# Attention steps at every second break between weight matmuls

### Which function is being tuned?

```python
def first_block(x, ...):
    for i in range(DEPTH):                       # 2
        hn = rmsnorm(x, attn_norm[i])
        if i % 2 == 0:
            x = x + mixer_dilated(hn, a_w_qkv[j], ...)   # q, k, v for 3 groups, 16 heads of 64
        else:
            x = x + mixer_moba(hn, b_w_qkv[j], ...)      # 256 tokens: one block, causal softmax
        x = x + conv_ffn(rmsnorm(x, ffn_norm[i]), ...)
    return x

def second_block(x, ...):
    proj = rms_norm(x, attn_norm) @ w_in
    y_dn = gated_deltanet_branch(...)
    y_swa = sliding_window_branch(...)           # 8 heads of 64, window 128
    merged = gates[:, :, 0] * (y_dn @ w_branch_dn) + gates[:, :, 1] * (y_swa @ w_branch_swa)
    x = x + merged @ w_out
    x = x + (silu(h2 @ w_gate) * (h2 @ w_up)) @ w_down
    return x
```

### Which lines change?

`pump` counts beats, and takes an attention step at every second beat only, or always when called with `attend` (which `wide` now passes as `alone`, in place of a further `attend`). The items of mixer A take one step instead of two; the weighting stands ahead of the scores at even steps and behind the turn at odd ones. In the other attentions the scores stand ahead of the turn. The two turns of a unit's queries and keys are put into one break, at an odd beat.

```diff
-    def pump(self, prepare=True):
-        while self.loq:
-            try:
-                next(self.loq[0])
-                break
-            except StopIteration:
-                self.loq.popleft()
+    def pump(self, prepare=True, attend=False):
+
+        self.beat += 1
+        if attend or self.beat % 2 == 0:
+            self.attend()
         for g in list(self.hiq):
...
-                self.pump(not last or not tt + hf)
-                if alone:
-                    self.attend()
+                self.pump(not last or not tt + hf, alone)
...
-            if a.halves:
-                if i < n:
-                    self.add("scores", a, base + i)
-                if 1 <= i <= n:
-                    self.add("weigh", a, base + i - 1)
-                yield
+            if a.halves and 1 <= i <= n and i % 2 == 0:
+                self.add("weigh", a, base + i - 1)
+            if i < n:
+                self.add("scores", a, base + i)
             if lag <= i < n + lag:
                 k = base + i - lag
                 self.add("turn", a, k, self.pt((a.name, "turn", k)))
             if a.halves:
+                if i <= n and i % 2:
+                    self.add("weigh", a, base + i - 1)
                 if i < n:
                     self.add("exps", a, base + i)
             else:
                 if 1 <= i <= n:
                     self.add("exps", a, base + i - 1)
-                if i < n:
-                    self.add("scores", a, base + i)
...
+                while self.beat % 2 == 0:
+                    yield
                 for tt in range(2):
                     self.add("qk_turn", a, n, tt, self.pt((a.name, "qk", n, tt)))
                     turned.append((n, tt))
                     assert turned == sorted(turned)
-                    yield
```

More of the change, by code:

```diff
@@ L242, in __init__ @@
         self.hiq, self.loq, self.late = deque(), deque(), deque()
-        self.split_up_to = 0
+        self.split_up_to = self.beat = 0
         self.slot = 0
```

### Where does the old version spend its time?

The page is one execution under the profiler, slowest core; times in us unless marked ns, Lnnn a source line. Parts: engine busy times, 40 slices in busy tenths (PEclk is TensorE's granted clock), DMA queues, the critical chain, the costliest instruction groups (busy, mean ns, idle before and its releaser), DMA issues.

```text
span 1226.0 us, 18008 instructions
## 1 busy us (share of the span) xinstructions
PE 1185.9 (97%) x7066; PEld 977.5 (80%) x7066; DVE 865.5 (71%) x1506; ACT 705.8 (58%) x1179; POOL 180.3 (15%) x250
## 2 busy tenths in 40 slices
PE   7999999999999999998899999999989999999998
PEld 5887778777888888875688888888867787888887
DVE  6588747875797778785578887877776377655654
ACT  6555565565765566576476565676763345654542
POOL 2073306350000000251110000011024000000000
PEclk9999999999999999999999999999999999999999
DMA  7743435432464554643337544463343133565551
GB/s 275 270 172 122 154 108 202 138 104 69 172 212 174 198 206 172 216 138 103 104 104 292 203 177 173 174 225 138 104 138 105 69 137 138 207 205 177 188 185 69
DMA packets 28579, 199.76 MB, mean 163 GB/s; under 512 B 3200, under 2 KB 3216, under 8 KB 5200
## 3 DMA queue, kind: packets, MB, share of 16 engines
q1 hardware_dynamic: 27504, 194.03, 45.1%
q0 software_dynamic: 848, 4.29, 0.9%
q10 hardware_dynamic: 144, 0.30, 0.1%
HBM read 195.99 MB, written 2.62 MB: 162 GB/s over the span
## 4 chain that ended last, share of the span: by engine, by line
PE 87%; DVE 5%; ACT 4%; issue 2%; POOL 1%; DMA 1%; POOLq 0%; SPq 0%; DVEq 0%; ACTq 0%
PE ps L2109 27%; PE ps L2142 20%; PE ps L2271 17%; PE ps L2275 9%; PE ps L2127 2%; PE ps L2216 2%; PE ps L2200 1%; PE ps L2175 1%; DVE wl L1640 1%; PE ps L2353 1%; PE ps L2162 1%; ACT wh L1371 1%; PE ps L2190 1%; POOL small L1216 1%; ACT arena L1427 1%
## 5 line engine op out<-in xcount | busy, mean ns | idle before, releaser
L1640 DVE TENSOR_TENSOR wl<-raw,wh 128x1024 fp32r<-128x1024 f32 (+1 forms) x366 | 437.6, 1224 | 48.1 <-ACT wh L1371 48.1
L1371 ACT ACTIVATE wh<-raw 128x1024 fp32r<-128x1024 f32 (+1 forms) x366 | 373.3, 1049 | 104.9 <-PE ps L2109 62.4
L2109 PE MATMUL ps<-wh,XX 128*128 128x512 f32 (+1 forms) x1056 | 282.0, 400 | 1.4 <-ACT XX L1387 0.8
L2271 PE MATMUL ps<-XX,wh 128*128 128x512 f32 x960 | 239.9, 392 | 0.0
L2109 PEld LDWEIGHTS ps<-wh,XX 128*128 128x128 f32 x1056 | 188.6, 189 | 41.2 <-issue 4.9
L2271 PEld LDWEIGHTS ps<-XX,wh 128*128 128x128 f32 x960 | 174.1, 189 | 32.1
L1216 POOL TENSOR_TENSOR small<-small,keep 128x8 f32<-128x8 f32 (+3 forms) x52 | 76.9, 1487 | 767.5 <-DVE small L1653 446.0
L2109 PE MATMUL ps<-wl,XX 128*128 128x512 f32 (+1 forms) x528 | 141.5, 390 | 1.7 <-DVE wl L1640 1.6
L2275 PEld LDWEIGHTS ps<-XX,wl 128*128 128x128 f32 x960 | 130.7, 190 | 11.3 <-DVE wl L1640 2.1
L2275 PE MATMUL ps<-XX,wl 128*128 128x256 f32 x960 | 134.2, 283 | 1.2 <-DVE wl L1640 1.2
L2142 PE MATMUL ps<-wh,HH 128*128 128x512 f32 x392 | 124.4, 399 | 0.3 <-ACT HH L1443 0.3
(11 more groups left out here) (231 smaller groups left out, 1192.4 us busy)
## 6 DMA issues: line engine op xcount, KB each, us to landing
raw<-in_w SPq DMA_DIRECT2D x181, 1024.0 KB, 4.9
scr<-arena POOLq DMA_DIRECT2D x1, 1536.0 KB, 9.2
raw<-in_w SPq DMA_DIRECT2D x2, 528.0 KB, 3.9
x<-in_xr SPq DMA_DIRECT2D x2, 512.0 KB, 6.1
x<-in_x SPq DMA_DIRECT2D x2, 512.0 KB, 8.1
arena<-scr POOLq DMA_DIRECT2D x1, 1024.0 KB, 10.3
out<-x SPq DMA_DIRECT2D x4, 256.0 KB, 2.0
arena<-in_c POOLq DMA_DIRECT2D x1, 716.0 KB, 4.4
```

The source lines that it names most:

```text
L1371: s.activation(K.wh[n % RING][:, o], K.raw[n % RAW][:, o], ACT.Copy).then_inc(S["hi"], 1)
L1640: v.tensor_tensor(K.wl[n % RING][:, o], K.raw[n % RAW][:, o], K.wh[n % RING][:, o].bitcast(F32), ALU.subtract).then_inc(S["lo"], 1)
L2109: e = pe.matmul(o, xa[:, 4 * si + j, t], wt[:, j, :], start=i == 0 and si == 0, stop=i == 11 and si == 1, skip_group_check=True)
L2271: e = pe.matmul(K.bank[b], h[:, k, cols], K.XX[:, k], start=k == 0, stop=False, skip_group_check=True)
```

### What were the times without the change?

| what | value |
|---|---|
| median of 3 runs | 1231.02 us (1228.06 to 1231.5) |
| profiled execution, its own time | 1227.92 us |
| its span | 1226.0 us |
| TensorE matmul busy | 1185.9 us (97%) |
| TensorE weight load busy | 977.5 us (80%) |
| VectorE busy | 865.5 us (71%) |
| ScalarE busy | 705.8 us (58%) |
| GpSimd busy | 180.3 us (15%) |
| chain that ended last | PE 87%, DVE 5%, ACT 4%, issue 2%, POOL 1%, DMA 1% |

### What did the forecast say?

TensorE, busy 97% of the span, was taken to bound the kernel. Plus 8 (mixer B), minus 3 (mixer A) and minus 3 (band attention) gave about plus 2 to 3 us on 1231: 1234 us, range 1224 to 1245.

### Did it help?

Change in run time: +1.1%.

The changed kernel takes 1244.24 us (median of 4 runs, 1243.73 to 1244.65) against 1231.07 us before (1228.06 to 1231.5). The ratio is 1.0112, with a 95% interval of 1.0087 to 1.0137: slower by 13.2 us, or 1.1%.

A forecast was written before the change was run, and what follows sets the result against it.

The forecast's parts named there:

- The loss in mixer B: Mixer B: attention at half rate leaves steps without weight matmuls beside them; net plus 8 us.
- 15 new minus 7 old: Mixer B: new pauses of 6 to 10 us for group 3, 5 for group 2, 2 for group 1; some 7 go.
- The gain in the band attention: Third block: at half rate about 4 us of turns' waits for VectorE go, later end costs about 1; minus 3.
- The gain in mixer A: Mixer A: some 36 breaks saved at 0.11 us, about 4 us, of which 3 counted.
- The paired turns: A unit's two turns share one break, counted among some 36 saved breaks; no separate size given.
- The way to the other side: Bare mixer B steps cost only what crowded ones do, other gains remain: 1224 us; faster given 0.27.

### Why was the prediction right or wrong?

The main cause of the 13.2 us is the halved pace of mixer B's attention. An item there had taken one step and one break; it now waits for every second break, and gets one step instead of two behind each quarter of the lone output matmuls. The groups no longer fit among the weight matmuls and end in stretches in which TensorE has nothing else to do. The kernel before with this part of the change alone took 1242.36 us (plus 11.2), and mixer B in it 181.7 us instead of 167.5; the changed kernel with this part alone taken back took 1234.30 us instead of 1244.24.

The forecast was 1234 us, slower with a chance of 0.45, range 1224 to 1245. The time, 1244.24, lies in the range and on the forecast side, but 10 us above the likeliest case. By stages the forecast was plus 8 in mixer B, minus 3 in mixer A and minus 3 in the third block; the profiled executions show plus 14.9, minus 2.8 and plus 3.5. The direction was right for the reason that was given. The misses in mixer B (6.9 us) and in the third block (6.5 us) point the same way; that the time still lies in the range, by 0.8 us, is luck in part. Term by term:

- The loss in mixer B, "net plus 8". The mechanism was right: group 1 ends bare (without weight matmuls in between) behind the first output matmul, half of group 2 behind the second, group 3 within the border. The forecast growth of the waits, 15 new minus 7 old, came out in sum: TensorE's waits in mixer B rose from 9.3 to 17.0 us, by 7.7. Its parts came out less well: 5.4 us for group 3 (forecast 6 to 10), 5.2 for group 2 (5) and 5.4 for group 1 (2), of which 4.0 are turns of the last unit's queries and keys that wait for GpSimd, which the forecast did not have. What failed is the term's size, for it counted waits only and put the slower clock behind them at nothing. Measured is plus 14.9: behind the waits the granted clock was 0.50, its 1.2 GHz level, and the same 795 matmuls kept TensorE busy 165.1 us instead of 158.0. With matmuls that nothing reads put into the waits, which held the clock at 1.00, mixer B took 176.4 us instead of 182.4. The clock is thus worth about 6 us here. The kernel before already had a stretch at 0.76 behind a wait of 2.66 us, from which this could have been read.
- The gain in the band attention, whose waits, about 4 us, "should go" at half the rate. Wrong in sign. The waits of its steps were 4.5 us before and 4.1 after, and the third block became 3.5 us longer instead of 3 shorter. With the band attention at its old pace again (mixer B's taken back in both) the third block went from 273.9 to 270.3 us, so the pace is the cause. Of these 3.6 us, 3.0 are the same 1930 matmuls keeping TensorE busy 259.4 us instead of 262.4: at half pace a stretch at the start of the delta rule runs at a clock of 0.62, at the old pace it runs at 1.00. The wait of 2.9 us ahead of that stretch is hardly longer than the one of 2.5 us at the old pace, but a second one of 1.0 us now ends 3.4 us behind it, where at the old pace the two lay 7.7 us apart. What moves them together is open. The exponentials also alternate more often with the SiLU of the convolution, so that ScalarE loads its table 17 times instead of 11 in roughly the first 180 us of the block, 1.28 us each; whether that delays VectorE's results was not tried by itself.
- The gain in mixer A, 3 us from 36 breaks saved. Right in size: 2.8 us less up to the first feed-forward part. The way there was off, so the size is luck in part: 18 breaks fewer were counted in the trace, not 36, so that at 0.11 us each they make 2 us (TensorE's busy time fell by 1.2), and the waits of the attention's stretch fell from 4.0 to 2.6 us, where the forecast had them growing.
- The paired turns were counted as a gain of saved breaks only. In mixer B at its old pace they cost: with that pace back, mixer B took 172.2 us, and with the two turns of a unit in separate breaks as well 168.6, the kernel 1228.41 us instead of 1234.30. That is 0.25% under the kernel before by the medians (interval 0.12% to 0.38%), but only 0.5 us by the quickest runs of each (1227.75 and 1228.23), and in mixer B the two wait alike.
- The way to the other side, that bare steps "cost only what the crowded ones cost today", did not happen: the last group takes 14 us from its first scores to the next weight matmul with nothing in between, and took 14 us before with four quarters of weight matmuls inside. The forecast counted five there.

One thing stays open. Mixer B's loss at half pace is 14.2 us in the kernel before and 10.3 us when it is taken back in the changed one; by the medians of the whole kernel the two are 11.2 and 9.9 us, so the gap is smaller than the single profiles make it. What there is of it goes with the pairing of the turns. With the pairing the items' waits, turns and PVs together, are 7.8 us instead of 5.7 at the old pace; why, when the groups merely start at other breaks, was not taken apart.

### What carries over to other kernels?

Where small dependent steps ride between large matmuls, count how many breaks there are against how many the steps need: at half the pace the tail falls behind the last large matmul and has nothing to hide behind. A forecast of new TensorE pauses has to look for slower matmuls behind them; in mixer B these took 7.1 us beside 7.7 us of added waits. Not every pause brings them: one of 3.12 us, in mixer B at its old pace, had a clock of 1.00 in the 7 us behind it. A rate that suits one stage (mixer A, whose items had taken two steps) should not be made global for stages whose items took one.

### What did the runs show of the hardware?

- Work that nothing reads, put into TensorE's waits, shortened the kernel by 7.6 us (1244.24 to 1236.65) with 59 more TensorE instructions in mixer B, as the granted clock stayed at 1.00 there. Too much of it (5.35 us of work in place of a wait of 2.73) made it slower than without, 1247.55 us.
- One fp32 matmul of 128x256 in this filler appears in the trace as two instructions of 0.22 us, so a row's count is not always the program's.
- Where ScalarE goes from exponentials to the SiLU and back, a table load stands in between each time, 1.28 us in the timeline after (L1422 exponential, L1541 SiLU, L1429 a copy, which comes without a load):

```profile
886.58 1.28 ACT L1541 ACT_TABLE_LOAD   x1
887.88 0.63 ACT L1541 ACTIVATE arena<-arena 128x512 f32<-128x512 f32 x1
888.41 0.47 ACT L1429 ACTIVATE arena<-ps 128x384 f32<-128x384 f32 x1
888.91 1.28 ACT L1422 ACT_TABLE_LOAD   x1
890.20 0.40 ACT L1422 ACTIVATE arena<-arena,small 128x129 f32<-128x129 f32 x1
```

The function behind a load starts 1.29 to 1.30 us after the load does here. The Trainium skill, "ScalarE: Activation LUTs", section "What ACT_TABLE_LOAD costs", gives about 1283 ns for the load and about 1380 ns of drain besides. The trace agrees on the load; it shows no drain here (0.03 us between the end of the work before the load, at 888.88, and the load), and the measurement decides.
